# A causal depthwise convolution by four phases of time on TensorE, and the sequence divided at token 2944 in place of 2816

## What was changed

Before, a convolution group was 128 channels, and each of the 31 taps took one matmul with a diagonal 128x128 matrix on all tokens of the half. Now a half's tokens are split by their index modulo 4 (four phases). A matmul's 128 partitions hold 32 channels by 4 phases, its columns are a quarter of the half's tokens, and a 128x128 matrix, dense in 32 small diagonals, takes 4 phases in to 4 phases out; 9 such matrices, for a delay of 0 to 8 groups of four tokens, hold all 31 taps. So a half has 16 groups of 32 channels x 9 matmuls.

- VectorE writes the gated values split by phase; 16 transfers a half on SyncE's queue (by_phases) move them from "128 channels" to "32 channels x 4 phases". After the layer norm and swish, 16 more a half (by_channels) move them back. The output projection then works on tokens in the order of phases, and the residual add puts them in their places.
- The matrices are built by VectorE (72x32 values a piece, 8 pieces) in pass 0 and stored to HBM. Later passes load them, but for 4 pieces that passes after a full pass build again.
- The convolution's eviction with its bias goes from ScalarE to VectorE, the cast to bf16 from VectorE to ScalarE. The layer-norm sums use a block matrix, 4 matmuls of a quarter of the columns in place of one. Statistics are kept for a quarter of the columns (128 partitions hold 4 phases). Swish is 4 small instructions a group in place of one.
- The order of TensorE is new: pooling projections of half 0, convolution of half 0, pooling projections of half 1, convolution of half 1, pooling maps of half 0; the output projection of half 0 begins with its pooling channels, and the pooling maps of half 1 go between its later groups. Pooling is done for each half by itself.
- y of the second half is stored in the next pass, and its x is loaded after that.
- The split is at token 2944: even cores do 512, 512, 448 a half; odd cores do state passes 512, 512, 448 and full passes 320, 256.

```diff
-SPLIT = 2816
+NPAR = 120
+HQ = 8
+SPLIT = 2944
 PLANS = (
-    (("full", 512), ("full", 512), ("full", 384)),
-    (("state", 512), ("state", 512), ("state", 384), ("full", 320), ("full", 320)),
+    (("full", 512), ("full", 512), ("full", 448)),
+    (("state", 512), ("state", 512), ("state", 448), ("full", 320), ("full", 256)),
...
+            cw_part = lambda e: cwa[:, 2 + e] if e < 3 else cwb[:, e - 3] if e < 6 else cwa[:, e - 6]
+            cw_built = lambda m: 8 if m == 0 else 4 if after_full(m) else 0
+            conv_w = lambda e: cw_part(e).rearrange("p (j d m) -> p j d m", j=2, d=9)
...
+                    banks.align(8)
+                    for q in range(4):
+                        pooled(q, 0, 4 + q)
+                    for g in range(4):
+                        convolved(m, g, 0)
+                        if g:
+                            ln_sums(m, g - 1, 0)
+                    for q in range(4):
+                        pooled(q, 1, 6 + q % 2)
+                        if q == 0:
+                            ln_sums(m, 3, 0)
+                    for g in range(4):
+                        convolved(m, g, 1)
+                        if g > 1:
+                            ln_sums(m, g - 2, 1)
+                    for g in range(4):
+                        pool_map(m, g, 0, g)
+                    ln_sums(m, 2, 1)
+                    ln_sums(m, 3, 1)
+                def convolved(m, g, s):
+                    tq = TQ[m]
+                    src = phased(m, a4, s, HQ + tq)
+                    free(g)
+                    banks.of["conv", m, g, s] = g
+                    w.wait_ge(a4_in[s], m)
+                    for j in range(4):
+                        if j % 2 == 0:
+                            w.wait_ge(*((d_mk, m, 2 * g + j // 2) if 2 * g < cw_built(m) else (cw_in[g], m)))
+                        for d in range(9):
+                            ins = pe.matmul(ps[:, g, j * tq:(j + 1) * tq], conv_w(2 * g + j // 2)[:, j % 2, d, :], src[:, g, j, HQ - d:HQ - d + tq],
+                                            start=d == 0, stop=d == 8, skip_group_check=True)
+                    ins.then_inc(cv_mm.h, cv_mm.mark(m, g, s))
+                    banks.free_at(g, (cv_ev, m, g, s))
+                def ln_sums(m, g, s):
+                    tq, b = TQ[m], 4 + 2 * s
+                    if g == 0:
+                        free(b)
+                        free(b + 1)
+                        banks.of["ln", m, s] = b
+                    for i, (sq, done) in enumerate(((cvb, cv_bf), (cvq, cv_sq))):
+                        w.wait_ge(done, m, g, s)
+                        for j in range(4):
+                            ins = pe.matmul(ps[:, b + i, 0:tq], block1.rearrange("p a b -> p (a b)"), sq[:, g, j * tq:(j + 1) * tq], start=(g, j) == (0, 0), stop=(g, j) == (3, 3))
+                    ins.then_inc(ln_mm.h, ln_mm.mark(m, g, s))
+                    banks.free_at(b, (ln_st, m, s, "mu"))
+                    banks.free_at(b + 1, (ln_st, m, s, "var"))
+                def pool_map(m, g, s, b):
+                    w.wait_ge(wp_in, "maps")
+                    w.wait_ge(po, m, g, s, "done")
+                    free(b)
+                    banks.of["pool", m, g, s] = b
+                    pe.matmul(ps[:, b, 0:N[m]], w1p[:, g, :], d_bf[:, g, cols(m, s)], start=True, stop=True).then_inc(po_mm.h, po_mm.mark(m, g, s))
+                    banks.free_at(b, (ca_p, m, g, s))
...
-                    for i, (j, s) in enumerate(CONV):
-                        b = i % 4
-                        free(b)
-                        banks.of["conv", m, j, s] = b
-                        w.wait_ge(d_mk, m, j)
-                        w.wait_ge(g_a, m, j, s)
-                        for k in range(31):
-                            o0 = HL + s * n - (30 - k)
-                            ins = pe.matmul(ps[:, b, 0:n], diag[:, j % 3, k, :], a_bf[:, j, o0:o0 + n], start=k == 0, stop=k == 30)
-                        ins.then_inc(cv_mm.h, cv_mm.mark(m, j, s))
-                        banks.free_at(b, (cv_ac, m, j, s))
-                        if i:
-                            ln_sums(*CONV[i - 1])
...
-                    return lambda: ln_sums(*CONV[-1])
...
+                        early = range(6) if l else (4, 5, 6, 7)
+                        late = (6, 7) if l else (0, 1, 2, 3)
...
+                            if l == 0 and s == 0 and mo >= 4:
+                                pool_map(m, mo - 4, 1, 6 + mo % 2)
...
+                    ln_rstd(m, 0)
+                    for q in range(1, 4):
+                        pooled(q, 1)
+                        swish(m, 0, q - 1)
+                    swish(m, 0, 3)
+                    for g in range(4):
+                        convolved(m, g, 1)
+                    for g in range(4):
+                        pool_copy(m, g, 0)
+                    ln_rstd(m, 1)
...
+                def swish(m, s, g):
+                    tq = TQ[m]
+                    dst = phased(m, cs, s, tq)
+                    w.wait_ge(ln_t, m, s, g, 1)
+                    for j in range(4):
+                        i = 4 * g + j
+                        ins = act.activation(dst[:, g, j, :], cv[:, g, j * tq:(j + 1) * tq], AF.Silu, bias=LNB[:, i:i + 1], scale=LNG[:, i:i + 1])
+                    ins.then_inc(ca_a.h, ca_a.mark(m, s, g))
+                def pool_copy(m, g, s):
+                    w.wait_ge(po_mm, m, g, s)
+                    src = by_phase(ps[:, banks.of["pool", m, g, s], 0:N[m]])
+                    dst = cat[:, g, cols(m, s)].rearrange("c (p t) -> c p t", p=4)
+                    act.activation(dst, src, AF.Identity, scale=PSC[:, g:g + 1]).then_inc(ca_p.h, ca_p.mark(m, g, s))
...
+                                dve.tensor_tensor(st[s][:, :, q, HQ:HQ + tq], by_phase(ps[:, banks.of["val", m, q, s], 0:n]), by_phase(tmp[:, i % 4, 0:n]), ALU.mult).then_inc(g_a.h, g_a.mark(m, q, s))
...
-                    for j in range(3):
-                        taps(m, j)
-                def taps(m, j):
-                    if j == 3:
-                        w.wait_ge(cv_mm, m, 0, 1)
-                    dve.tensor_tensor(diag[:, j % 3], ident.unsqueeze(1).to_broadcast([128, 31, 128]),
-                                      DWW[:, j, :].unsqueeze(2).to_broadcast([128, 31, 128]), ALU.mult).then_inc(d_mk.h, d_mk.mark(m, j))
-                def pool_group(m, g):
-                    src, lo, end = u32[:, g, :], 0, HL + 2 * N[m]
+                    dve.tensor_copy(ah, st[1][:, :, :, tq:HQ + tq])
+                    for g in range(3):
+                        pool_group(m, g, 0)
+                        convolved(m, g, 0)
+                    convolved(m, 3, 0)
+                    ln_statistics(m, 0)
+                    for g in range(4):
+                        ln_chunk(m, 0, g)
+                    convolved(m, 0, 1)
+                    pool_group(m, 3, 0)
+                    convolved(m, 1, 1)
+                    convolved(m, 2, 1)
+                    pool_group(m, 0, 1)
+                    convolved(m, 3, 1)
+                    pool_group(m, 1, 1)
+                    ln_statistics(m, 1)
+                def conv_weights(m, e):
+                    w.wait_ge(c_taps, "taps")
+                    w.wait_ge(c_dve, "mask32")
+                    dve.tensor_tensor(cw_part(e).rearrange("p (a c) -> p a c", c=32), mask32.unsqueeze(1).to_broadcast([128, 72, 32]),
+                                      taps_sb[:, e * 72:(e + 1) * 72].unsqueeze(2).to_broadcast([128, 72, 32]), ALU.mult).then_inc(d_mk.h, d_mk.mark(m, e))
...
+                def conv_weights_in(m, es, *ready):
+                    w.wait_ge(cw_out, 7)
+                    w.wait_ge(*ready)
+                    for e in es:
+                        sp.dma_start(out=cw_part(e), in_=cw_d[e]).then_inc(cw_in[e // 2].h, cw_in[e // 2].mark(m, by=16))
+                def by_phases(m, s):
+                    w.wait_ge(g_a, m, 3, s)
+                    w.wait_ge(halo, m, "second" if s else "in")
+                    src, dst = phased(m, a_st, s, HQ + TQ[m]), phased(m, a4, s, HQ + TQ[m])
+                    for g in range(4):
+                        for p in range(4):
+                            sp.dma_start(out=dst[32 * p:32 * p + 32, g], in_=src[32 * g:32 * g + 32, p]).then_inc(a4_in[s].h, a4_in[s].mark(m, by=16))
+                def by_channels(m, s):
+                    src, dst = phased(m, cs, s, TQ[m]), phased(m, ct, s, TQ[m])
+                    w.wait_ge(g_mm, m, "u", 3, 1)
+                    for g in range(4):
+                        w.wait_ge(ca_a, m, s, g)
+                        for p in range(4):
+                            sp.dma_start(out=dst[32 * g:32 * g + 32, p], in_=src[32 * p:32 * p + 32, g]).then_inc(ct_in[s].h, ct_in[s].mark(m, by=16))
                 for m in range(NP):
+                    if after_state(m):
+                        conv_weights_in(m, range(6, 8), h_tr, m - 1, 7)
```

(92 more changed lines are left out.)

283 lines of the change are left out of this document (130 added, 153 removed).

## What the kernel has to compute

```python
D_MODEL, BATCH, SEQ, DEPTH, CHUNK, EPS = 1024, 4, 4096, 2, 64, 1e-6
D_CONV = D_POOL = 512; CONV_WIDTH = 31; POOL_WINDOWS = (2, 4, 8, 16)
HG_HEADS, HG_DK, D_FF = 8, 128, 2816

def swiglu_ffn(h, w1, w3, w2):
    return (jax.nn.silu(h @ w1) * (h @ w3)) @ w2

def conv_pool_mixer(h, w_in, dw_w, dw_b, ln_g, ln_b, pool_w, pool_scale, w_out):
    z = h @ w_in
    a_val, a_gate, u = z[..., :D_CONV], z[..., D_CONV:2 * D_CONV], z[..., 2 * D_CONV:]
    a = a_val * jax.nn.sigmoid(a_gate)
    a = causal_depthwise_conv(a, dw_w, width=31) + dw_b
    a = jax.nn.silu(layernorm(a, ln_g, ln_b))          # over the 512 channels
    # u: 4 groups of 128 channels, trailing mean over 2/4/8/16 tokens, minus the token
    d = (pooled - ug)
    p = jnp.einsum('btgc,gcd->btgd', d, pool_w).reshape(B, T, D_POOL) * pool_scale
    return jnp.concatenate([a, p], axis=-1) @ w_out

def hgrn2_mixer(h, w_in, lb, gn_g, w_out):
    # q, f, i, g = split(h @ w_in); gated linear recurrence over chunks with a
    # 128x128 state per head; head RMSNorm; times silu(g); @ w_out
    ...

def reference(x, ...):
    h = x
    for layer in range(DEPTH):
        hn = rmsnorm(h, norm_mix_g[layer])
        mix = conv_pool_mixer(hn, ...) if layer % 2 == 0 else hgrn2_mixer(hn, ...)
        h = h + mix
        h = h + swiglu_ffn(rmsnorm(h, norm_ffn_g[layer]), ...)
    return rmsnorm(h, final_g)
```

## Where the time went without the edit

| | us |
|---|---|
| kernel before, median of 3 (2370.24 to 2374.8) | 2370.36 |
| the profiled execution, its own time | 2372.28 |
| its span (slowest core, core 7) | 2370.6 |
| TensorE busy in the span | 2222.9 (94%) |
| VectorE busy | 937.7 (40%) |
| ScalarE busy | 872.0 (37%) |
| GpSimd busy | 314.8 (13%) |
| matmuls of the convolution, core 7 | 221.0 |

### Its profile

One profiled execution on the slowest core, in us unless ns is written; L12 is line 12 of the kernel. 1 busy time (PEld: TensorE's weight loads), 2 busy tenths in 40 slices (PEclk: granted clock), 3 DMA queues, 4 the chain that ended last, 5 costly groups with the idle time before them and its releaser, 6 DMA issues.

```text
span 2370.6 us, 39994 instructions; the slowest of 8 cores (2245.3 to 2370.6 us)
## 1 busy us (share of the span) xinstructions
PE 2222.9 (94%) x14896; PEld 1346.7 (57%) x14896; DVE 937.7 (40%) x1528; ACT 872.0 (37%) x1400; POOL 314.8 (13%) x600
## 2 busy tenths in 40 slices
PE   5999999899999998999998989998999989998996
PEld 1444444654444446556656757666676757666674
DVE  2653211546612124652224742157323642167322
ACT  3252111652611127352117352168322351177311
POOL 1001101110021011102011112111211112111210
PEclk8999999999999999999999999999999999999998
DMA  6316705531275165317456339365766548464844
GB/s 135 49 22 95 110 4 99 126 46 27 36 110 82 25 122 82 54 32 132 64 103 117 54 51 176 63 105 81 156 116 103 143 70 158 83 97 67 142 86 94
DMA packets 102898, 208.48 MB, mean 88 GB/s; under 512 B 10416, under 2 KB 22832, under 8 KB 102704
## 3 DMA queue, kind: packets, MB, share of 16 engines
q0 software_dynamic: 85776, 181.05, 47.4%
q1 hardware_dynamic: 16928, 24.78, 3.2%
HBM read 381.56 MB, written 5.24 MB: 163 GB/s over the span
## 4 chain that ended last, share of the span: by engine, by line
PE 75%; DVE 8%; ACT 8%; issue 5%; DMA 4%; SPq 0%; DVEq 0%; ACTq 0%; POOLq 0%
PE ps L360 65%; PE ps L429 7%; DMA w<-ffn_w 2%; DVE hn L950 2%; DMA hT<-xT 1%; PE ps L347 1%; DVE hT L961 1%; ACT L672 1%; DVE hnB L950 1%; DVE cv L1037 1%; DVE cv L1039 0%; ACT sqr L664 0%; ACT L799 0%; ACT L722 0%; ACT cat L747 0%
## 5 line engine op out<-in xcount | busy, mean ns | idle before, releaser
L360 PE MATMUL ps<-hn,w 128*128 128x320 bf16 (+2 forms) x6464 | 1093.5, 329 | 28.6 <-DVE hn L950 19.5
L360 PEld LDWEIGHTS ps<-hn,w 128*128 128x128 bf16 x6464 | 634.0, 99 | 472.4 <-issue 72.4
L360 PE MATMUL ps<-h,w 128*128 128x320 bf16 (+2 forms) x2464 | 412.0, 327 | 11.6 <-DMA w<-ffn_w 11.0
L1078 DVE TENSOR_TENSOR h<-ps,tmp 128x320 bf16<-128x320 f32 (+2 forms) x308 | 171.9, 558 | 590.4 <-PE ps L360 572.2
L1269 POOL DMA_DIRECT2D w<-ffn_w x364 | 192.4, 529 | 1409.2 <-PE ps L360 1408.4
L767 ACT ACTIVATE tmp<-ps 128x320 f32<-128x320 f32 (+2 forms) x308 | 150.5, 490 | 605.3 <-PE ps L360 605.2
L360 PEld LDWEIGHTS ps<-h,w 128*128 128x128 bf16 x2464 | 240.8, 98 | 174.7 <-issue 15.3
L664 ACT ACTIVATE sqr<-hT 128x320 bf16<-128x320 f32 (+2 forms) x288 | 145.0, 529 | 477.3 <-DVE hT L961 467.1
L961 DVE TENSOR_TENSOR hT<-hT,ps 128x320 f32<-128x320 f32 (+2 forms) x224 | 123.3, 553 | 421.9 <-PE ps L360 421.9
L429 PE MATMUL ps<-a_bf,diag 128*128 128x512 bf16 (+2 forms) x1240 | 221.0, 336 | 0.0
L429 PEld LDWEIGHTS ps<-a_bf,diag 128*128 128x128 bf16 x1240 | 120.3, 97 | 95.0
(11 more groups left out here) (134 smaller groups left out, 1364.0 us busy)
## 6 DMA issues: line engine op xcount, KB each, us to landing
w<-ffn_w POOLq DMA_DIRECT2D x308, 256.0 KB, 5.5
w<-ffn_w POOLq DMA_DIRECT2D x56, 704.0 KB, 7.9
w<-hg_w_in POOLq DMA_DIRECT2D x112, 256.0 KB, 7.6
w<-cp_w_in POOLq DMA_DIRECT2D x60, 256.0 KB, 4.8
w<-cp_w_out POOLq DMA_DIRECT2D x40, 256.0 KB, 4.4
hT<-xT SPq DMA_DIRECT2D x4, 2048.0 KB, 12.1
hT<-xT SPq DMA_DIRECT2D x4, 1280.0 KB, 6.5
y<-hT SPq DMA_DIRECT2D x4, 1280.0 KB, 5.6
```

The lines of the kernel that those rows point to most:

```text
L360: ins = pe.matmul(out, lhs(k), rhs(k), start=first and i == 0, stop=last and i == len(ks) - 1)
L1078: dve.tensor_tensor(h1[:, j, cols(m, s)], ps[:, banks.of["up_b", m, l, j, s], 0:n], tmp[:, i % 4, 0:n], ALU.mult).then_inc(f_h1.h, f_h1.ma ...
```

## Timing with the edit

New time over old: 0.9683, so faster.

| | us |
|---|---|
| kernel before, median of 4 (2369.47 to 2374.8) | 2370.3 |
| changed kernel, median of 4 (2291.2 to 2299.66) | 2296.47 |
| ratio | 0.9683 (95%: 0.966 to 0.9705) |
| profiled execution, changed | 2295.12, span 2293.6 (core 1) |

The account below looks back on a forecast made before the run. TensorE was taken to bound the kernel. Even cores: 2250 - 100 + 89 + 18 = 2257 us; odd: 2371 - 137 - 43 + 30 = 2221; predicted 2258 us, range 2236 to 2292.

Parts of the forecast that it names:

- the 107 that were forecast for it: Convolution on odd cores: 221.0 us for 1240 matmuls falls to 84, saving 137 us, less 30 us given back.
- That TensorE bounds the mixers: First half-pass stretch around the convolution: TensorE works 74.39 of 76.00 us, so removed matmuls count almost fully until something else ends last.
- The price of the new matmuls: Convolution: 58.6 ns each, the 128-column price also charged for 112, 80 and 64 columns; 84 us for 1440 on odd cores.
- The charge of 6 us a pass: Regrouping by DMA, matrix weights and VectorE's work give back an estimated 6 us a pass: 18 us even, 30 odd.
- the 4.7 MB of matrices written in pass 0: Pass 0: convolution weights written ahead of the second half's regrouping, counted within the 6 us a pass given back.
- The division of the sequence: Split moves 128 tokens: even cores pay 89 us; odd cores gain 43 us (+46 in state passes, -89 in full).
- a column was priced at 0.426 ns: Moved tokens: each column costs 0.426 ns more per matmul, from 0.2211 against 0.1666 us at 512 and 384 columns.
- the order of the two kinds of core: End of the kernel: even cores at 2257 us become slowest, odd cores end at 2221 us.
- The strongest way to end slower: SyncE's queue: small transfers queue behind weights and stores, delaying layer-norm chains; 36 us more a pass ends odd cores at 2400; slower 0.03.

## Looking back

### Why the direction was right and the time too low

The main cause of the gain: the causal depthwise convolution needs 9 dense 128x128 matrices on a quarter of the columns in place of 31 diagonal ones on all, and TensorE's time for it on an odd core fell from 221 to 83.2 us. With the new convolution alone the kernel took 2318.3 us in place of 2372.4, with the new division of the sequence alone 2353.2; together 2296.5. On odd cores, which end last, the convolution alone brought 58 us of the 107 that were forecast for it (137 saved less 30 given back): its mixers became 74 us shorter, but its first projection came 20 us later.

**That TensorE bounds the mixers, so that matmuls removed count almost fully.** (A mixer is the stretch of a pass from its first input projection of layer 0 to its last output projection.) The forecast took this from one stretch of a pass with 512 columns, where TensorE worked 74.39 of 76.00 us. It held for the kernel before, where TensorE worked 562.9 of the 593.6 us of core 1's five mixers, and it stopped to hold after: 436.5 of 528.3 us. TensorE had 126.4 us less to do there and the mixers became 65.3 us shorter. This is the step that failed, and the largest term of the miss. It failed most where matmuls are narrowest: the last pass, 256 tokens a half, took 94.3 us in its mixer on core 1, but 84.8 with the division alone and the old convolution, though TensorE's work fell from 73.6 to 59.0 us.

**The price of the new matmuls.** Forecast 84 us at 58.6 ns each from another 128-column form, charged for the narrower ones too; measured 83.2 us. The sum is right, its parts partly by luck: a matmul took 65 ns at 128 columns (37.6 us for 576), 62 at 112, 53 at 80 and 43 at 64 (12.3 us for 288), part of them at a lower granted clock, and the errors cancel. Of the 137 us to be saved 126 showed in TensorE's work in the mixers; the layer-norm sums need four matmuls where one did (320 in place of 80 on core 1), and what else makes up the 11 us wasn't split.

**The charge of 6 us a pass for what is given back** (to transfers, to the matrices' traffic and to VectorE). The idle time of TensorE in the mixers rose by 61.3 us on odd cores (29.2 to 90.5), 12 a pass, where 6 a pass, 30 in all, were charged. The changed kernel without its regrouping transfers had mixers 30 us shorter on odd cores and 27 on even ones, and 66.4 us of idle time in those of odd cores. Of the 37 us by which that still exceeds the kernel before, 20 are waits for ScalarE's casts ahead of the layer-norm sums, which the kernel before did not have: a chain of eviction on VectorE, cast on ScalarE and sum on TensorE. VectorE's other work is part of it: with 12 of 20 pooling additions a pass left out the mixers shortened by 12 us and these waits by 5.5. What then remains was not split further.

**Where the transfers cost.** The forecast named the queue, and blamed the 4.7 MB of matrices written in pass 0. That write cost next to nothing: there TensorE waited 0.8 us for transfers on core 0 and not at all on core 1. The largest price lay in passes that follow a full pass, 12.4 to 13.8 us each on cores 0 and 1; in the three passes of core 1 between its first and its last the waits were 2.2, 3.5 and 6.1 us. On an even core sixteen small transfers were issued 1 us behind a store of 2 MB and took 22.5 us to be issued; TensorE stood still for 12.8 us. The chain that ended last, in order of time, on core 0 of the changed kernel:

```profile
823.30 0.99 DVE a_st L1050
824.42 10.03 SPq L1453
834.50 1.46 SPq L1453
...
845.65 0.59 SPq L1453
846.29 3.90 DMA a<-a_st
850.42 3.44 PE ps L458 x36
```

One issue took 10.0 us, where others took 0.59. With the store issued behind the transfers all sixteen were issued in 10.1 us and the wait was 4.2 us, but TensorE then waited 4.6 us for the second half's transfers, which were issued no earlier. The Trainium skill (DMA: Bandwidth & Descriptors, section "Queues, rings and completion order") says that each DMA engine consumes a queue's descriptors in ring order. The trace agrees: behind the store the first of the small transfers landed 20.7 us after its issue, and 10.5 us after it with the store moved.

**The division of the sequence** at token 2944 in place of 2816. For even cores 89 us were forecast, and the division alone cost them 87.6. For odd cores a gain of 43 was forecast, and it gave 22. Outside the mixers it gave 28.2 us where about 43 was expected, and in the mixers it took 5.2. The last pass shrank from 320 to 256 columns a half and by 62.7 us outside its mixer, where some 80 of the 89 were forecast: a column was priced at 0.426 ns, the step from 512 to 384, while between 320 and 256 a matmul fell from 140.4 to 116.2 ns (530.1 us / 3776 and 230.6 us / 1984), 0.38 ns a column, and the idle time of that stretch grew by some 7 us on core 1 (38.6 to 45.3).

**What the forecast didn't have: the start.** Odd cores reached their first projection at 48.5 us in place of 29.3, even ones at 34.5 in place of 42.5. About 4 us on each are VectorE building four of the eight pieces of the convolution's matrices ahead of the first normalization, here on core 1:

```profile
42.62 0.63 ACT L716 ACTIVATE rstd<-rstd 128x512 f32<-128x512 f32 x1
44.73 2.55 DVE L1088 TENSOR_TENSOR cwb<-mask,taps_sb 128x2304 bf16<-128x2304 bf16 x1
47.20 5.38 DVE L1009 SCALAR_TENSOR_TENSOR hn<-hT,par_sb,rstd 128x512 bf16<-128x512 f32 x8
```

The reciprocal roots are there at 43.25 us, the normalization begins at 47.20. The rest is an exchange between the cores of a pair: with the two programs swapped in the branch that picks them odd cores started at 32.3 us and even ones at 50.9. The program that stands second starts to load later, with the changed kernel's programs in either order. The swap did not make the kernel faster (2301.4 us), since even cores then came last. Why the kernel before, with the same order of branches, had its odd cores ahead isn't settled; there SyncE issued x at 2.7 us on both cores 0 and 1, and only GpSimd's weights came later on core 1 (15.0 us against 3.6).

On odd cores the sum of the misses is 19 us of start, 39 of mixers (107 forecast, 67.5 measured) and 11 outside them, together 70, against 68 between 2221 us and their mean of 2289 (the forecast started from 2371 us, 2 above the mean of before). The even cores were forecast within 16 us, in part by luck: the new convolution alone saved them 53.6 us (2247.6 to 2194.0) where 82 were forecast, and the division beside it cost 78.8 where 89 were. They are not the ones that end last: the forecast had the order of the two kinds of core the wrong way round.

**The strongest way to end slower** was small transfers queued behind weights and stores. The mechanism was real, at 12 to 14 us in a pass after a full pass and up to 6 elsewhere, far from the 36 more a pass that it would have taken.

### What to carry to other kernels

When much of a bound engine's work in a stage is taken away, price the stage anew from the chains of the other engines: here half of 126 us came back, and the narrowest pass took 9 us longer than with the old convolution. Small transfers on which an engine will wait should stand on a queue with no megabyte store or load just ahead of them, and moving the large one behind helps only until the next small ones that have to wait for it. Where cores run different programs, compare also when each first reaches its work: here the start alone moved one kind of core by 19 us.

### What the runs showed of the hardware that was not expected

- SyncE took 0.59 to 0.65 us for most issues of a small transfer with no store just ahead of them (sixteen in 10.1 us); so 64 of them a pass, at 34 and 32 KB each, would keep the queue for some 40 us, an estimate (64 x 0.63).
- After a wait the convolution's first matmuls ran slower in the traces. On core 0, 54 matmuls of 128 columns took 3.20 us in pass 0, at a granted clock of 1.00 there, and 4.44 us behind the idle 12.8 us, where the granted clock was 0.87 over the next 10.6 us. On core 1, behind 13.8 idle us, it was 0.77 over 10 us. With the store moved behind the transfers the same 54 matmuls took 4.81 us behind waits of 4.2 and of 4.6 us, so the loss did not grow with the wait. Here a wait cost more than its length.
- VectorE's gating product of 512 columns took 0.69 us reading consecutive columns of PSUM and SBUF and 1.06 us reading them by phase, every fourth value at a time, with the output still consecutive in runs of 128.
- The changed kernel's programs in the two arms of a branch didn't start together: on core 1 the second began its first load on SyncE at 5.7 us, and its issue took 4.8 us, where the first on core 0 began at 2.75 and took 0.7. In the kernel before, SyncE of both began at 2.7 us, and only GpSimd's first weights were late in the second (15.0 us against 3.6).
